# Row maxima of an attention stage on half the array's rows, two heads at a time

## Chip, cores and metric

One core of a Trainium2 chip runs the program. The metric is the device time of one execution in microseconds, the median of several runs. TensorE's full clock is 2.4 GHz.

## What is computed

One step of a streaming encoder layer: a projection of 2048 prompt rows and 64 sample rows, a convolution branch, a sparse attention branch, and an output projection. The change touches the attention alone:

```python
logits = jnp.einsum('bqhgd,bqkhd->bqhgk', qg, k_sel) * (HEAD_DIM ** -0.5)   # HEAD_DIM = 64
logits = jnp.where(valid[:, :, None, None, :], logits + bias, -jnp.inf)
p = jax.nn.softmax(logits, axis=-1)
o = jnp.einsum('bqhgk,bqkhd->bqhgd', p, v_sel)
```

There are 16 query heads in 4 groups of 4 (`GROUP = 4`), each group with one key/value head of 64 channels. The softmax subtracts a per-query maximum before the exponential; any value close to the true maximum gives the same result, since it cancels.

## The kernel before

Stages run one after another with a barrier between: setup, row projections, gates and key selection, attention, branches, output. The attention stage works through 68 *units*: 4 groups x 17 query tiles (16 prompt tiles of 128 queries, one sample tile of 64), the tiles in the order 0, 15, 1, 14, ..., 16. Tile t of the prompt sees 128(t + 1) keys; the sample tile 1088. A unit's keys are taken in blocks of 128, two blocks to a *pair*, and a pair is one *step* (308 steps with work, of `plan.steps`).

`AttentionPlan` writes the order out by hand. Step s issues on TensorE, in program order: the scores of pair s (`scores(j, k)` for its two blocks: L1682 with stacked high and low parts of the keys, L1685 with 65 rows, for the last two blocks of a unit two bias products L1692, then the mask product L1694), the values of pair s - 2 (`values`: L1713, L1714, L1715 for each block), and between these the *row maxima* `largest(u, h, c)` (L1741) of a unit that is several steps ahead. Row maxima are taken for each head h of the unit and each chunk c of up to 512 keys, one matmul each of 128 queries by the chunk, in plain numbers 688 of them. `todo` holds the 0 to 4 chunks that the plan placed in this step; one is issued after each of `scores(j, 0)`, `scores(j, 1)`, `values(v, 0)`, `values(v, 1)`. The items go head by head, all chunks of head 0 first. At a unit's end come the shift (L1750), and transposes of the results (L1759, L1768).

A chunk's result goes to one of three PSUM banks, used in turn (`ring`, `RING = 3`); `ring_free` makes TensorE wait until VectorE has read the one three places back. VectorE adds mask or bias row and takes the maximum (L1867), and after the step's chunks splits the exponentials of the step's pair (L1912), which ScalarE made (L1813, L1814). The last chunk of a head needs a biased row made by GpSimd (`nears`, L1653 and L1654) in one of two buffers, freed when the head two before has been read. GpSimd also splits each unit's queries into high and low parts (L1634, L1636) and prepares the next group's keys between heads 1 and 2 of units 8 to 12 of a group (`group_values`, `group_keys`, `group_high`, `group_bias`).

Operands. `qhi[u]` holds the high parts of the queries twice, on rows 0 to 63 and 64 to 127. `kst[g]` holds the high parts of the keys on rows 0 to 63 and the low parts (key minus high part) on rows 64 to 127. `k2[g]` holds the high parts of the keys again on rows 0 to 63 and ones on row 64. L1682 multiplies `kst` by `qhi` over 128 rows, L1685 `k2` by the queries' low parts over 65 rows. L1741 uses the same `kst` and `qhi` over 128 rows, so it contracts high query by high and low key. For group 0 the parts are made by ScalarE (L1796, L1798; `k2` by L1802) and VectorE (L1845, L1847, through `ktmp0`); for later groups by GpSimd (L1611, L1612, L1614 through `ktmp`, L1621).

Of the kernel before, what the change touches and what calls it, by code (L numbers as in the profile page):

```python
# [15 lines left out]
F32 = mybir.dt.float32  # L16
F32R = mybir.dt.float32r
# [3 lines left out]
ALU = mybir.AluOpType  # L21
# [4 lines left out]
P = 128  # L26
# [8 lines left out]
HEADS, KV, HD = 16, 4, 64  # L35
GROUP = HEADS // KV
# [1312 lines left out]
class AttentionPlan:  # L1349
# [7 lines left out]
    def __init__(self):  # L1357
        self.units = [(g, t) for g in range(KV) for t in self.TILES]
        self.blocks = [-(-keys_of(t)[1] // P) for _, t in self.units]
        self.first, self.pairs = [], []  # L1360
        for u, n in enumerate(self.blocks):
            self.first.append(len(self.pairs))
            self.pairs += [(u, list(range(b, min(b + 2, n)))) for b in range(0, n, 2)]
        self.last = self.first[1:] + [len(self.pairs)]
        self.last = [n - 1 for n in self.last]

        items = [(u, h, c) for u in range(len(self.units)) for h in range(GROUP) for c in range(len(self.chunks(u)))]
        latest, step, room = [], None, 0
        for u, h, c in reversed(items):
            due = self.first[u] - 3  # L1370
            if step is None or due < step:
                step, room = due, self.MOST
            elif room == 0:
                step, room = step - 1, self.MOST
            room -= 1
            latest.append(step)
        latest.reverse()
        self.begin = latest[0] - 2
        placed, step, count = [], self.begin, 0
        for item, by in zip(items, latest):  # L1380
            u = item[0]
            opens = max(self.last[u - 3] + 1, min(self.last[u - 3] + 3, self.first[u] - 7)) if u >= 3 else self.begin
            while step < opens or (step < by and count >= (3 if step % 3 == 0 else 2)):
                step, count = step + 1, 0
            assert step <= self.first[u] - 3
            placed.append((step,) + item)
            count += 1
        self.end = len(self.pairs) + self.LAG + 4
        self.steps = range(self.begin, self.end)
        self.chunks_at = {s: [x[1:] for x in placed if x[0] == s] for s in self.steps}  # L1390
        done = [max(x[0] for x in placed if x[1] == u) for u in range(len(self.units))]
        at = lambda when: {s: [u for u, w in enumerate(when) if w == s] for s in self.steps}
        self.negate_at = at(done)
        self.shift_at = at([s + 1 for s in done])
        self.copy_at = at([n + self.LAG for n in self.last])
        self.rows_at = at([n + self.LAG + 1 for n in self.last])
        self.cols_at = at([n + self.LAG + 2 for n in self.last])

        count = len(self.units)
        self.queries_at = at([self.last[u - 5] + 1 if u >= 5 else self.begin for u in range(count)])  # L1400
        self.gates_at = at([self.last[u - 3] + self.LAG + 3 if u >= 3 else self.begin for u in range(count)])
        self.store_at = at([n + self.LAG + 3 for n in self.last])
        per = len(self.TILES)
        self.group_at = {self.last[per * (g - 1) + 3] if g else self.begin: g for g in range(KV)}

        self.slot, turns = {}, []
        for s in self.steps:
            turns += [("max",) + x for x in self.chunks_at[s]] + [("shift", u) for u in self.shift_at[s]]
            for key in ([("max",) + x for x in self.chunks_at[s]] + [("rows", u) for u in self.rows_at[s]]
                        + [("cols", u) for u in self.cols_at[s]]):  # L1410
                self.slot[key] = len(self.slot)
            turns += [("rows", u) for u in self.rows_at[s]] + [("cols", u) for u in self.cols_at[s]]
        self.turn = {key: n for n, key in enumerate(turns)}
        self.former = {key: turns[n - self.RING] for n, key in enumerate(turns) if n >= self.RING}
# [27 lines left out]
def attention_stage(nc, mem, x, out, scr, masks):  # L1442
# [12 lines left out]
    with ExitStack() as ctx:  # L1455
# [24 lines left out]
        zs, ident4, ident_r = parts[41:43], parts[43], parts[44]  # L1480
        mx, rinv = parts[45:47]
        plo = [nc.alloc_sbuf_tensor_at(f"at_plo{i}", [P, 2, 512], F32R, offset=mem.at[f"at{22 + i}"]) for i in range(3)]
        ktmp = nc.alloc_sbuf_tensor_at("at_ktmp", [P, KPAD // 2], F32R, offset=mem.at["at7"])
        st = [mem.psum[0][:, k * 1024:(k + 1) * 1024].rearrange("p (b n) -> p b n", b=2) for k in range(2)]
        acc, ring = mem.bank(4), [mem.bank(5 + k) for k in range(plan.RING)]

# [4 lines left out]
        s_neg, s_zp, s_aux, s_acc, s_ri, s_gate = (sem(n) for n in ("neg", "zp", "aux", "acc", "ri", "gate"))  # L1491
        POOL_SET, DVE_SET = 4, 5
        low = slice(HD, P)
        s_k2, s_pad, s_front, s_brow, s_fhi = (sem(n) for n in ("k2", "pad", "front", "brow", "fhi"))
        FRONT = KPAD // 2
        ktmp0 = nc.alloc_sbuf_tensor_at("at_ktmp0", [P, KPAD], F32R, offset=mem.at["at22"])
        block = ctx.enter_context(nc.Block())

        def bank(key):
            return ring[plan.turn[key] % plan.RING]  # L1500
# [83 lines left out]
        def _(pool):  # L1584
# [20 lines left out]
            def group_keys(g, c):  # L1605
                b = g % 2
                pool.wait_ge(s_near, GROUP * (NTL * (g - 1) + 9 + c) + 2)
                if c == 0:
                    pool.wait_ge(s_k, 32 * (g + 1))
                cols = slice(c * (KPAD // 2), (c + 1) * (KPAD // 2))  # L1610
                nc.gpsimd.tensor_copy(k2[b][0:HD, cols], kst[b][0:HD, cols].bitcast(F32))  # L1611
                nc.gpsimd.tensor_copy(ktmp[low, :], kst[b][low, cols].bitcast(F32)).then_inc(s_ktmp, 1)  # L1612
                pool.wait_ge(s_ktmp, 4 * g + 2 * c + 1)
                nc.gpsimd.tensor_tensor(kst[b][low, cols], kst[b][low, cols].bitcast(F32), ktmp[low, :].bitcast(F32), ALU.subtract).then_inc(s_ktmp, 1)  # L1614
                pool.wait_ge(s_ktmp, 4 * g + 2 * c + 2)

            def group_high(g):
                b = g % 2
                pool.wait_ge(s_near, GROUP * (NTL * (g - 1) + 11) + 2)
                pool.wait_ge(s_ktmp, 4 * g + 4)  # L1620
                nc.gpsimd.tensor_copy(kst[b][0:HD, :], kst[b][0:HD, :].bitcast(F32)).then_inc(s_kst, 1)  # L1621
                pool.wait_ge(s_kst, g + 1)

            def group_bias(g):
# [42 lines left out]
        def _(pe):  # L1667
            def scores(j, k):
# [8 lines left out]
                dst = st[j % 2][:, k, 0:n]  # L1677
                if k == 0 and j >= 2:
                    pe.wait_ge(s_phi, j - 1)
                if j == 0 and k == 0:  # L1680
                    pe.wait_ge(s_k2, 1)
                nc.tensor.matmul(dst, kst[g % 2][:, keys], qhi[u % 3][:, 0:n], start=True, stop=False)  # L1682
                if j == plan.first[u] and k == 0:
                    pe.wait_ge(s_aux, u + 1)
# [41 lines left out]
            def largest(u, h, c):  # L1726
# [4 lines left out]
                if h == 0 and c == 0:  # L1731
# [4 lines left out]
                    if u == 1 or u and u % NTL == 0:  # L1736
# [1 line left out]
                        pe.wait_ge(s_ktmp, 4 * g + 4)  # L1738
                ring_free(("max", u, h, c))
                at = h * plan.queries(u)  # L1740
                nc.tensor.matmul(bank(("max", u, h, c))[:, 0:w], qhi[u % 3][:, at:at + P], kst[g % 2][:, key0:key0 + w],  # L1741
                                 start=True, stop=True).then_inc(s_rp, 1)

            def shift(u):

# [26 lines left out]
            for s in plan.steps:  # L1772
                j, v = plan.pair(s), plan.pair(s - plan.LAG)
                todo = list(plan.chunks_at[s])
                for k in range(2):
                    if j is not None and k < len(pairs[j][1]):
                        scores(j, k)
                    if todo:
                        largest(*todo.pop(0))
                for k in range(2):  # L1780
                    if v is not None and k < len(pairs[v][1]):
                        values(v, k)
                    if todo:
                        largest(*todo.pop(0))
                for u in plan.shift_at[s]:
                    shift(u)
                for u in plan.rows_at[s]:
# [5 lines left out]
        def _(act):  # L1793
            nc.scalar.preload_act_table(ACT.Exp)
            act.wait_ge(s_front, 32)
            nc.scalar.copy(kst[0][0:HD, 0:FRONT], kst[0][0:HD, 0:FRONT].bitcast(F32)).then_inc(s_fhi, 1)  # L1796
            act.wait_ge(s_k, 32)
            nc.scalar.copy(kst[0][0:HD, FRONT:KEYS], kst[0][0:HD, FRONT:KEYS].bitcast(F32)).then_inc(s_kst, 1)  # L1798
            act.wait_ge(s_fhi, 1)
            act.wait_ge(s_kst, 1)  # L1800
            act.wait_ge(s_pad, 1)
            nc.scalar.copy(k2[0][0:HD, :], kst[0][0:HD, :].bitcast(F32)).then_inc(s_k2, 1)  # L1802
            act.wait_ge(s_set, POOL_SET + DVE_SET)
            for s in plan.steps:
                j = plan.pair(s)
# [23 lines left out]
        def _(dve):  # L1829
# [8 lines left out]
            for c in range(2):  # L1838
# [3 lines left out]
                else:  # L1842
                    dve.wait_ge(s_pad, 2)
                    dve.wait_ge(s_k, 32)
                nc.vector.tensor_copy(ktmp0[low, cols], kst[0][low, cols].bitcast(F32)).then_inc(s_ktmp, 1)  # L1845
                dve.wait_ge(s_ktmp, 2 * c + 1)
                nc.vector.tensor_tensor(kst[0][low, cols], kst[0][low, cols].bitcast(F32), ktmp0[low, cols].bitcast(F32), ALU.subtract).then_inc(s_ktmp, 1)  # L1847
            nc.vector.memset(k2[1][HD:VW, :].bitcast(F32), 1.0).then_inc(s_set, 1)  # L1848
            dve.wait_ge(s_set, POOL_SET + DVE_SET)

# [639 lines left out]
```

## Time and profile before

| | |
|---|---|
| median of 3 runs | 3624.35 us (3620.21 to 3627.34) |
| profiled execution | 3627.55 us, its span 3625.3 us |
| PE (TensorE matmul) busy | 3405.5 us, 94% |
| PEld (weight loads) busy | 2912.9 us, 80% |
| DVE (VectorE) busy | 2689.1 us, 74% |
| ACT (ScalarE) busy | 1436.1 us, 40% |
| POOL (GpSimd) busy | 1136.2 us, 31% |
| L1741, matmul | 688, 336.1 us busy, mean 499 ns |
| mean granted TensorE clock | 0.972 of full speed |

The first row maximum starts at 1880.4 us, the first scores (L1682) at 1904.9, the last at 2979.4. Busy times of matmuls are modelled: a matmul is displayed from its start until its last result is out, so neighbours overlap in the display and a matmul's duration is more than its share of the engine's time. The spacing of starts tells that share. PEld is a row of its own because a weight load can run beside a matmul. "128*65" are active rows and columns of the array, "128x512" the moving operand.

### The profile page before, as it was taken

The page shows a single profiled execution, that of the slowest core. Times are in us where ns is not written, and L with a number is a line of the kernel's source. Part 1 is how long each engine was busy: PE and PEld are TensorE (multiplying, and loading weights), DVE is VectorE, ACT ScalarE, POOL GpSimd, SP SyncE. Part 2 cuts the span into 40 slices and gives each one's busy share as a digit, 9 for nine tenths or more (in the row PEclk, how much of TensorE's full clock was granted, in tenths as well). Part 3 has the DMA queues.
Part 4 walks back from the last instruction along what each step waited for, and adds up shares of the span by engine and source line. Part 5 has one row for each costly group of instructions (what it writes and reads, how often), then busy time and mean ns, then how long its engine had stood idle before and what let it go on. Part 6 is the DMA issues. An engine that isn't in the chain of part 4 may idle for free. (4 is left out here: it accounts for less than half of the span.)

```text
span 3625.3 us, 49208 instructions
## 1 busy us (share of the span) xinstructions
PE 3405.5 (94%) x18839; PEld 2912.9 (80%) x18839; DVE 2689.1 (74%) x4109; ACT 1436.1 (40%) x1774; POOL 1136.2 (31%) x897
## 2 busy tenths in 40 slices
PE   5988999999999899999969999999999999989998
PEld 1888788999999899999956666666566669988887
DVE  1432788889899879999967888887887765667443
ACT  2210666988810000010015555555555650234121
POOL 2222111453335000000023734733733424654200
PEclk9999998999999999999979999999999999999999
DMA  8185437455554633454443113113111106667443
GB/s 295 42 235 201 133 107 169 163 169 175 182 183 167 249 141 133 166 178 161 144 121 75 31 33 73 33 33 70 27 33 38 32 28 224 197 211 254 136 141 118
DMA packets 386299, 480.18 MB, mean 132 GB/s; under 512 B 49086, under 2 KB 307278, under 8 KB 385617
## 3 DMA queue, kind: packets, MB, share of 16 engines
q1 hardware_dynamic: 321041, 269.39, 25.5%
q10 hardware_dynamic: 54976, 171.17, 13.5%
q0 software_dynamic: 10112, 37.49, 2.6%
q8 instruction: 90, 1.47, 0.2%
q14 instruction: 80, 0.66, 0.1%
HBM read 296.97 MB, written 187.02 MB: 133 GB/s over the span
## 5 line engine op out<-in xcount | busy, mean ns | idle before, releaser
L1069 PE MATMUL psum<-ha,gt 128*128 128x352 f32 x8136 | 1354.8, 325 | 11.0 <-DVE gq_lo L1277 7.2
L1069 PEld LDWEIGHTS psum<-ha,gt 128*128 128x128 f32 x8136 | 1325.3, 189 | 15.4 <-issue 9.5
L1340 DVE SCALAR_TENSOR_TENSOR cv<-cv,vecs,cv 128x1056 f32<-128x1056 f32 (+1 forms) x480 | 598.8, 1326 | 0.0
L1912 DVE TENSOR_TENSOR at_plo<-at,at 128x1024 fp32r<-128x1024 f32 (+2 forms) x308 | 426.3, 1384 | 153.2 <-ACT at L1814 151.5
L1813 ACT ACTIVATE at<-psum 128x1024 f32<-128x1024 f32 (+2 forms) x308 | 293.2, 952 | 439.8 <-PE psum L1694 439.7
L663 PE MATMUL psum<-br,br 128*128 128x352 f32 x2304 | 388.5, 330 | 31.5 <-DVE br L2273 16.5
L663 PEld LDWEIGHTS psum<-br,br 128*128 128x128 f32 x2304 | 381.7, 192 | 35.9 <-issue 18.3
L1741 PE MATMUL psum<-at,at 128*128 128x512 f32 (+5 forms) x688 | 336.1, 499 | 53.0 <-DVE at L1848 24.4
L737 DVE TENSOR_SCALAR_CACHE_REDUCE gl<-gt,gl 128x1792 bf16<-128x1792 f32 (+8 forms) x263 | 337.7, 1350 | 1.2
L1654 POOL TENSOR_TENSOR at<-at,cv 128x256 f32<-128x256 f32 (+2 forms) x272 | 216.9, 801 | 384.3 <-DVE at L1867 380.3
L1190 ACT ACTIVATE gt<-psum 128x1056 f32<-128x1056 f32 x80 | 84.0, 1050 | 618.4 <-PE psum L1069 597.0
L708 ACT ACTIVATE gl<-gt,gl 128x2048 bf16<-128x2048 f32 (+6 forms) x224 | 314.0, 1404 | 15.9 <-DVE gl L753 12.5
L1046 POOL TENSOR_TENSOR gt<-gt,ones 128x1024 fp32r<-128x1024 f32 x60 | 123.7, 2061 | 601.0 <-PE psum L1069 593.3
L1814 ACT ACTIVATE at<-psum 128x1024 fp32r<-128x1024 f32 (+2 forms) x308 | 290.8, 944 | 0.0
L1867 DVE CUSTOM_DVE_ANT_0 at<-psum,cv 128x512 bf16<-128x512 f32 (+4 forms) x416 | 231.3, 577 | 37.9 <-PE psum L1741 35.6
L1682 PE MATMUL psum<-at,at 128*128 128x512 f32 (+1 forms) x580 | 247.6, 427 | 0.0
L1713 PE MATMUL psum<-at,at 128*65 128x512 f32 (+1 forms) x580 | 235.6, 406 | 6.3 <-ACT at L1826 3.6
L1685 PE MATMUL psum<-at,at 65*128 65x512 f32 (+1 forms) x580 | 227.2, 392 | 0.0
L1715 PE MATMUL psum<-at_plo,at 128*65 128x512 f32 (+1 forms) x580 | 225.2, 388 | 0.0
L1694 PE MATMUL psum<-at,cv 128*128 128x512 bf16 (+1 forms) x580 | 224.8, 388 | 0.0
L1714 PE MATMUL psum<-at,at 128*65 128x512 f32 (+1 forms) x580 | 224.6, 387 | 0.0
L1292 DVE SCALAR_TENSOR_TENSOR gt<-gt,wi,gt 128x768 f32<-128x768 f32 (+10 forms) x168 | 188.2, 1127 | 33.0 <-ACT gt L1239 25.0
(253 smaller groups left out, 4635.7 us busy)
## 6 DMA issues: line engine op xcount, KB each, us to landing
scratch_ws<-gt SPq DMA_DIRECT2D x112, 512.0 KB, 4.0
gt<-scratch_ws ACTq DMA_DIRECT2D x110, 512.0 KB, 4.9
gt<-in_w_in_dram SPq DMA_DIRECT2D x60, 512.0 KB, 5.7
scratch_gm<-gt ACTq DMA_DIRECT2D x32, 528.0 KB, 3.0
br<-scratch_gm ACTq DMA_DIRECT2D x32, 528.0 KB, 3.7
scratch_m<-br POOLq DMA_DIRECT2D x32, 528.0 KB, 5.9
at<-scratch_q SPq DMA_DIRECT2D x128, 128.0 KB, 2.8
su<-in_ada_w_dram SPq DMA_DIRECT2D x6, 2048.0 KB, 22.9
```

What stands on the lines that cost most here:

```text
L663: last = self.nc.tensor.matmul(self.psum[b][:, j, 0:W // 3], w[b][:, c, :], a[:, c, j * (W // 3):(j + 1) * (W // 3)], start=(c == 0 and k ...
L708: nc.scalar.activation(junks[(done + k) % 2][:, 0:keys_of(t)[1]], part_of(scores, t), ACT.Sign, bias=cells["candidate"][:, j:j + 1].bitcas ...
L737: nc.vector.tensor_scalar(junks[k % 2][:, 0:keys_of(t)[1]], part_of(scores, t), threshold[:, j:j + 1].bitcast(F32), None, compare, ALU.add ...
L1069: return nc.tensor.matmul(of[:, j, 0:W // 3], part[:, c, :], a[:, c, j * (W // 3):(j + 1) * (W // 3)], start=(c == 0 and k == 0), stop=(c ...
L1340: ins = nc.vector.scalar_tensor_tensor(to[:, 0:width], mine[:, k_:k_ + width], tap, to[:, 0:width], ALU.mult, ALU.add)
L1682: nc.tensor.matmul(dst, kst[g % 2][:, keys], qhi[u % 3][:, 0:n], start=True, stop=False)
L1713: nc.tensor.matmul(acc[0:VW, 0:n], vst[g % 2][:, v, 0, :], phi[j % 3][:, k, 0:n], start=(b == 0), stop=False)
L1741: nc.tensor.matmul(bank(("max", u, h, c))[:, 0:w], qhi[u % 3][:, at:at + P], kst[g % 2][:, key0:key0 + w], start=True, stop=True).then_inc ...
L1813: nc.scalar.activation(prob[j % 3][:, 0:len(mine), 0:n], src, ACT.Exp)
L1814: nc.scalar.activation(phi[j % 3][:, 0:len(mine), 0:n], src, ACT.Exp).then_inc(s_phi, 1)
L1867: nc.vector.tensor_tensor_reduce(out=junk[r % 2][:, 0:w], in0=bank(("max", u, h, c))[:, 0:w], in1=other, scale=1.0, scalar=LOWEST, op0=ALU ...
L1912: nc.vector.tensor_tensor(plo[j % 3][:, 0:len(mine), 0:n], prob[j % 3][:, 0:len(mine), 0:n], phi[j % 3][:, 0:len(mine), 0:n].bitcast(F32), ...
```

## The change

Row maxima contract over 64 rows. Even heads use rows 0 to 63 (`qhi` and `k2`), odd heads rows 64 to 127 (`qhi` and `kst`), both with the high parts of the keys alone. For that `kst` is turned round: low parts on rows 0 to 63, high parts on rows 64 to 127; `k2` is written directly by the first copy of the split, and the temporaries, ScalarE's copy L1802 with its wait, and one GpSimd copy in each of `group_keys` go away. The items are ordered two heads at a time (chunk 0 of heads 0 and 1, chunk 1 of both, ...), the plan gives steps of 4 or 2 in place of 3 or 2, and `two_heads` issues two at once: the first two items of a step after `scores(j, 0)`, the others after `values(v, 0)`.

```diff
-        items = [(u, h, c) for u in range(len(self.units)) for h in range(GROUP) for c in range(len(self.chunks(u)))]
+        items = [(u, h + k, c) for u in range(len(self.units)) for h in range(0, GROUP, 2) for c in range(len(self.chunks(u))) for k in range(2)]
...
-            while step < opens or (step < by and count >= (3 if step % 3 == 0 else 2)):
+            while step < opens or (step < by and count >= (4 if step % 6 == 0 else 2)):
...
@@ GpSimd, group_keys and group_high
-                nc.gpsimd.tensor_copy(k2[b][0:HD, cols], kst[b][0:HD, cols].bitcast(F32))
-                nc.gpsimd.tensor_copy(ktmp[low, :], kst[b][low, cols].bitcast(F32)).then_inc(s_ktmp, 1)
+                nc.gpsimd.tensor_copy(k2[b][0:HD, cols], kst[b][0:HD, cols].bitcast(F32)).then_inc(s_ktmp, 1)
                 pool.wait_ge(s_ktmp, 4 * g + 2 * c + 1)
-                nc.gpsimd.tensor_tensor(kst[b][low, cols], kst[b][low, cols].bitcast(F32), ktmp[low, :].bitcast(F32), ALU.subtract).then_inc(s_ktmp, 1)
+                nc.gpsimd.tensor_tensor(kst[b][0:HD, cols], kst[b][0:HD, cols].bitcast(F32), k2[b][0:HD, cols].bitcast(F32), ALU.subtract).then_inc(s_ktmp, 1)
...
-                nc.gpsimd.tensor_copy(kst[b][0:HD, :], kst[b][0:HD, :].bitcast(F32)).then_inc(s_kst, 1)
+                nc.gpsimd.tensor_copy(kst[b][low, :], kst[b][low, :].bitcast(F32)).then_inc(s_kst, 1)
...
@@ TensorE
-                if j == 0 and k == 0:
-                    pe.wait_ge(s_k2, 1)
...
-                nc.tensor.matmul(bank(("max", u, h, c))[:, 0:w], qhi[u % 3][:, at:at + P], kst[g % 2][:, key0:key0 + w],
+                half, keys = (slice(0, HD), k2) if h % 2 == 0 else (low, kst)
+                nc.tensor.matmul(bank(("max", u, h, c))[:, 0:w], qhi[u % 3][half, at:at + P], keys[g % 2][half, key0:key0 + w],
                                  start=True, stop=True).then_inc(s_rp, 1)
+
+            def two_heads(items):
+
+                for item in items:
+                    largest(*item)
...
-                    if todo:
-                        largest(*todo.pop(0))
+                    if k == 0:
+                        two_heads(todo[0:2])
                 for k in range(2):
                     if v is not None and k < len(pairs[v][1]):
                         values(v, k)
-                    if todo:
-                        largest(*todo.pop(0))
+                    if k == 0:
+                        two_heads(todo[2:])
...
@@ ScalarE
-            nc.scalar.copy(kst[0][0:HD, 0:FRONT], kst[0][0:HD, 0:FRONT].bitcast(F32)).then_inc(s_fhi, 1)
+            nc.scalar.copy(kst[0][low, 0:FRONT], kst[0][low, 0:FRONT].bitcast(F32)).then_inc(s_fhi, 1)
...
-            act.wait_ge(s_fhi, 1)
-            act.wait_ge(s_kst, 1)
-            act.wait_ge(s_pad, 1)
-            nc.scalar.copy(k2[0][0:HD, :], kst[0][0:HD, :].bitcast(F32)).then_inc(s_k2, 1)
...
@@ VectorE
-                nc.vector.tensor_copy(ktmp0[low, cols], kst[0][low, cols].bitcast(F32)).then_inc(s_ktmp, 1)
+                nc.vector.tensor_copy(k2[0][0:HD, cols], kst[0][0:HD, cols].bitcast(F32)).then_inc(s_ktmp, 1)
                 dve.wait_ge(s_ktmp, 2 * c + 1)
-                nc.vector.tensor_tensor(kst[0][low, cols], kst[0][low, cols].bitcast(F32), ktmp0[low, cols].bitcast(F32), ALU.subtract).then_inc(s_ktmp, 1)
+                nc.vector.tensor_tensor(kst[0][0:HD, cols], kst[0][0:HD, cols].bitcast(F32), k2[0][0:HD, cols].bitcast(F32), ALU.subtract).then_inc(s_ktmp, 1)
```

## Rows read from the trace of the kernel before

**Rows 1.** Busy time of each engine (count), granted clock, DMA, in three stretches

```profile
62.00:97.00 35.00, 34.50 (x110) 9.05 (x107) 7.67 (x16) 0.22 (x1) 0.00 (x0) 1.00 0.56 204
1880.00:1905.00 25.00, 13.10 (x31) 7.16 (x31) 12.18 (x46) 0.58 (x1) 17.45 (x21) 0.50 0.12 30
1905.00:2980.00 1075.00, 1047.83 (x5063) 674.47 (x5062) 856.28 (x1973) 619.29 (x748) 500.96 (x547) 0.99 0.17 41
```

**Rows 2.** Who waited for whom, 1905 to 2980 us: total, times, longest

```profile
PE psum L1741 <- POOL at L1636: 12.6, 11, 2.2
...
DVE at L1867 <- POOL at L1654: 0.8, 2, 0.4
```

**Rows 3.** Timeline in mid-stage, PE and PEld: start, duration, engine, line, out<-in

```profile
2399.57 0.40 PE L1713 MATMUL psum<-at,at 128*65 128x512 f32 x1
...
2400.26 0.40 PE L1682 MATMUL psum<-at,at 128*128 128x512 f32 x1
2400.26 0.19 PEld L1685 LDWEIGHTS psum<-at,at 65*128 65x128 f32 x1
...
2400.74 0.39 PE L1694 MATMUL psum<-at,cv 128*128 128x512 bf16 x1
...
2400.78 0.50 PE L1741 MATMUL psum<-at,at 128*128 128x320 f32 x1
...
2401.11 0.40 PE L1682 MATMUL psum<-at,at 128*128 128x512 f32 x1
```

**Rows 4.** Groups of L1741 by shape, whole execution: count, busy, mean ns

```profile
L1741 PE MATMUL psum<-at,at 128*128 128x512 f32 x448 | 235.6, 537 | 27.8 <-POOL at L1636 23.7 <-DVE at L1888 2.4 <-DVE at L1867 1.7
...
L1741 PE MATMUL psum<-at,at 128*128 128x128 f32 x64 | 22.4, 361 | 24.6 <-DVE at L1848 24.4
```

**Rows 5.** Timeline around a transpose of 64 active rows

```profile
2181.32 0.41 PE L1759 MATMUL psum<-ident,at 65*128 65x65 f32 x4
...
2181.66 0.20 PEld L1768 LDWEIGHTS psum<-ident,at 64*128 64x128 f32 x2
2181.66 0.34 PE L1768 MATMUL psum<-ident,at 64*128 64x64 f32 x2
2181.92 0.19 PEld L1682 LDWEIGHTS psum<-at,at 128*128 128x128 f32 x1
2181.93 0.50 PE L1682 MATMUL psum<-at,at 128*128 128x512 f32 x1
...
2182.03 0.19 PEld L1685 LDWEIGHTS psum<-at,at 65*128 65x128 f32 x1
2182.26 0.40 PE L1685 MATMUL psum<-at,at 65*128 65x512 f32 x1
```

**Rows 6.** Timeline where the same line has 128 active rows

```profile
2408.01 0.38 PE L1768 MATMUL psum<-ident,at 128*128 128x128 f32 x2
...
2408.11 0.19 PEld L1682 LDWEIGHTS psum<-at,at 128*128 128x128 f32 x1
```

**Rows 7.** Timeline in the setup, around transposes of 2 active rows

```profile
62.31 1.88 PE L359 MATMUL psum<-su,su 128*2 128x512 f32 x4
...
64.12 0.32 PEld L335 LDWEIGHTS psum<-ident,su 2*128 2x128 f32 x4 [0.86 <-issue]
64.12 0.41 PE L335 MATMUL psum<-ident,su 2*128 2x2 f32 x4
...
64.46 0.09 PEld L359 LDWEIGHTS psum<-su,su 128*2 128x2 f32 x2
```

**Rows 8.** Timeline where row maxima run alone, ahead of the first scores

```profile
1895.21 9.02 PE L1741 MATMUL psum<-at,at 128*128 128x512 f32 x15
...
1897.54 0.29 PEld L1741 LDWEIGHTS psum<-at,at 128*128 128x128 f32 x1 [0.32 <-DVE at L1867]
```

**Rows 9.** The page's costliest groups, VectorE: count, busy, mean ns

```profile
L1912 DVE TENSOR_TENSOR at_plo<-at,at 128x1024 fp32r<-128x1024 f32 (+2 forms) x308 | 426.3, 1384 | 153.2 <-ACT at L1814 151.5
...
L1867 DVE CUSTOM_DVE_ANT_0 at<-psum,cv 128x512 bf16<-128x512 f32 (+4 forms) x416 | 231.3, 577 | 37.9 <-PE psum L1741 35.6
```

## What the change will do to the time, predicted before it was run

> **What bounds the kernel now.** The stages of this kernel run one behind the other with a barrier between, so a change in the attention stage counts by what it does to that stage's length. The chain that ended last reaches back only through the output stage and says nothing here. I read the busy time by stretches first: between 1905 and 2980 us (the attention stage once its pipeline is full, 1075.0 us) TensorE is busy 1047.8 us, VectorE 856.3, ScalarE 619.3, GpSimd 501.0, at a granted clock of 0.99 of full speed [rows 1]. TensorE's busy time is modelled, so I checked it against its waits: for another engine the largest sum in that stretch is 12.6 us, in 11 waits for GpSimd's split of a new unit's queries [rows 2], a hundredth of it. Then I read the spacing of starts in the middle of the stage: six matmuls of 512 columns, each with another stationary, start between 2399.57 and 2400.74, 0.234 us apart, and the weight loads are hidden, because a load starts together with the matmul before it (both at 2400.26) [rows 3]. 512 columns at 2.4 GHz (the full clock) take 0.213 us, so a stream of them loses only about 0.01 to 0.02 us on each. TensorE is the bound, by its columns.
>
> The matmul in question is L1741 (row maxima). Its displayed mean is no price: it follows L1694, whose displayed start lies early. The price is read from the starts around it: from L1694 at 2400.74 to L1682 at 2401.11 are 0.37 us for 512 and 320 columns, so L1741 with 320 columns costs 0.37 - 0.235 = 0.135 us, which is 320/2.4 GHz (0.133) and next to nothing [rows 3]. I take w/2.4 + 0.01 us for one. Of the 688, 448 are 512 wide and 64 only 128 [rows 4]; the columns follow from the keys of a head: 128 x (1 + ... + 16) for the prompt tiles and 1088 for the sample, 18,496, and by four heads and four groups 295,936: 123.3 us of streaming and, with 0.01 us each, 130 us of the stage.
>
> **The change part by part.** (1) *What it saves.* The two heads of a pair stand on different halves of the rows. If both stream at once, a pair of width w takes w/2.4 in place of 2w/2.4: 344 pairs, 61.7 us of streaming in place of 123.3, and 344 fewer spacings of 0.01 us. This is the most that can be saved, 65 us.
>
> (2) *What a change between full height and half height costs.* The rows of before have such changes, though not on L1741. At unit ends of the sample tile L1768 transposes with 64 active rows between neighbours of 65 and of 128. Four L1759 spread over 0.41 us, one lasting 0.23, so each streams 0.06 us; the last began at 2181.50 and was through at 2181.56, but L1768's first load starts at 2181.66: 0.10 us in which nothing is loaded. Going back, L1768's second matmul began at 2181.66 + 0.34 - 0.22 = 2181.78 (0.22 us is the duration of one such transpose), was through at 2181.84, and L1682's load starts at 2181.92, 0.08 us later. Its matmul is shown from 2181.93 with 0.50 us where 0.40 is usual, and the next starts at 2182.26, 0.235 us behind a real start of 2182.03: so the load itself is bare for another 0.10 us [rows 5]. From stream end to the next real start: 0.19 to 0.20 us. Where the same L1768 has 128 active rows, L1682's load starts at 2408.11, together with L1768's second matmul, and nothing is lost [rows 6]. The setup shows it again with 2 active rows: four L359 of 0.59 us each cover 1.88 us, so they are 0.43 apart and the last began at 63.60 and was through at 64.03, L335's load starts at 64.12, 0.09 us later; L335's last began at about 64.12 + 0.41 - 0.20 = 64.33, and the load of L359 starts at 64.46, 0.13 us after that start and about 0.10 after its stream [rows 7]. Four such places in the attention stage and five in the setup look alike. I take 0.095 us until a load may start and 0.10 us for the bare load, 0.195 us a change, and each pair has two changes, since L1682, L1685, L1694 and L1713 around it all use more than 64 rows: 0.39 us a pair.
>
> The Trainium skill, page "TensorEngine Tiling (Array Packing)", section Key Properties, says that "changing tiling mode (not just tile) drains the TensorE"; rows 5 and 7 agree, with 0.09 us and then the bare load. By the up to twofold speedup that the same page names for row tiling, without that sentence, the change would be a gain of about 65 us; with it, a loss. That is the rule that speaks against this change.
>
> (3) *The second load of the pair.* No row of before shows two 64-row matmuls on different halves. Bounds: the second load may go beside the first (0 us), or behind it, so that the second head starts 0.10 us after the first (in rows 5 L1685's load starts at 2182.03, 0.11 us after L1682's), or the two heads may not stream together at all (w/2.4 + 0.01 us, on average 0.19). I take 0.10 us, the nearest row, since there is one stream of loads in every row. The page "TensorE: Matmul & The Clock Gate" of the Trainium skill, Part 3, section The mechanism, has matmuls on different row groups start about 4 ns apart; by it the sum below would be about 33 us lower, and no run yet shows which holds.
>
> (4) *The sum for TensorE.* After: 344 x (0.39 + 0.10) + 61.7 = 230 us. Before: 130 us, and 344 x 0.01 for the spacing behind each pair, 133.7 us. Difference 96.6 us. By width, one pair changes by 0.46 - w/2.4: +0.25 us at 512, +0.41 at 128; no width gains. Ten pairs carry nothing: those of the first two units, which run before any scores. There L1741 stands alone, 15 within 9.02 us (0.60 us each), with loads that wait 0.3 us each for VectorE to free one of the three banks [rows 8], and pairs next to each other change no height. They were counted with 8 x 0.25 + 2 x 0.41 = 2.8 us. Left: 93.8 us.
>
> (5) *What longer steps absorb.* A step (two blocks of keys) is now 1075/308 = 3.49 us and becomes 3.8. GpSimd has as much longer to split the next unit's queries, so of the 12.6 us that TensorE waits for it [rows 2] some goes: 11 waits, 0.3 to 0.5 us each, 4 us; bounds 0 and 12.6.
>
> (6) *VectorE and the ring.* It needs for a step 2.33 passes of 0.58 + 0.08 us and one L1912 of 1.38 us [rows 9], 2.9 us of 3.49, and the count is unchanged. The new placement gives steps of 4 and 2 items in place of 3 and 2, in pairs back to back with three banks. In a step of 4 VectorE needs 4.0 us; TensorE then needs twelve matmuls of 0.23 and two pairs of 0.70, 4.2 us: still the later. The second head of a pair waits for the bank two reads back; the pairs stand about 2 us apart, so VectorE has read the first by then. The last chunks of heads 0 and 1 now come together, and GpSimd's biased rows (L1654) for the next unit come free later; VectorE waits for them 0.8 us now in all [rows 2]. I take 0; if each of the 16 one-chunk units behind a long one waited 0.7 us for one such row, 11 us, part of it hidden.
>
> (7) *The edits in the key preparation.* ScalarE's copy L1802 and the wait before the first scores go; both were over 26 us before the first scores, 0. GpSimd loses six copies of 64x1600 (about 2 us each, 12 us of an engine that is 47% busy); the split L1847 moves to the other half of the rows with the same shape. L1741 starts behind L1848's memset as before, which is unchanged. No queue gets a new DMA and no engine a new wait. 0 us.
>
> Sum: 3627.55 (profiled execution: span 3625.3 and 2.25 around it) + 93.8 - 4 = 3717.3. The median of the runs shown is 3.2 us below the profiled one, so 3714.
>
> **The rivals.** *A: the changes of height are cheap, and it is faster.* The loads in rows 5 and 7 that start late all carry a semaphore wait, so the 0.09 us could be the wait and not the height; then two heads for one stream saves 65 us, or 31 if the second load stays bare: 3560 to 3593. Mechanism: loads go ahead as in rows 3; place: each of 688 changes; it decides once a change costs under (65 - 34)/688 = 0.05 us. Against it: what the waits wait for differs (ring, queries, setup copies), the delay is the same 0.08 to 0.10 us, and loads with waits in rows 3 and 6 have none. 12%. *B: no net change.* A change at 0.05 us with the second load bare; no row is near. 3%: 3617 to 3631. *C: the clock falls.* The stage is at 0.99 now, but the stretch before it, where single L1741 stand with gaps of 0.3 us [rows 8], ran at 0.50, that is 1.2 GHz; the setup with its short gaps of L335 ran at 1.00 [rows 1]. Gaps of 0.2 us twice a pair are nearer to the latter. If the stage's mean fell to 0.93, 1165 us would grow by some 6%, 70 us: 3785. 7%. *D: it doesn't do what it says, the heads stream one after the other.* Each pair then costs w/2.4 + 0.01 in place of 0.10 extra: +30.7 us, 3745; inside the range.
>
> **How the numbers follow.** The forecast with its bounds 78%: D on top gives 3745, with one more clock dip and the 11 us of (6) 3760; the low end takes the second load at 0 (-34 us) and one bare load in each pair hidden in the drain (-34): 3646. The range 3646 to 3760 is this case's own and holds a little under 8 in 10; the rest is A and B below and C above, so it is also the range given. Predicted 3714 us. What a measurement of this kernel can tell from no change is 0.2%, 7 us. Faster 12%, same 3%, slower 85%.
>
> **What would show it.** Right: in the changed kernel L1741's load starts about 0.09 us after the stream before it has ended and not with it; from the matmul before a pair of width 512 to the one behind it the starts lie 0.23 + 0.70 us apart; the stage grows to about 1165 us while VectorE's busy time stays at 856; TensorE's streaming falls and its idle time grows. The second head's start, 0.10 us behind the first, settles (3). Wrong: loads of L1741 that start with the matmul before (A), a granted clock under 0.97 in the stage (C), or waits of TensorE for VectorE or GpSimd that grow beyond 10 us, which would mean that the ring of three banks or the biased rows bind.

## The result, and the profile after

The changed kernel takes 3688.86 us (median, 3677.77 to 3696.30) against 3622.28 us of the kernel before on the same chip: ratio 1.0179, 95% interval 1.0162 to 1.0196, 67 us slower. The profiled execution spans 3681.8 us, 56.5 more than before; the attention stage, from its first row maximum to its last transpose, grew by 62 us (1873.3 to 3038.9 against 1880.4 to 2983.8), and the stages around it differ by 6 us the other way. They do so from run to run: in the traces below the first row maximum starts between 1871.0 and 1880.7 us.

The busy time of each engine from 1905 us until the stage is through:

```profile
1905.00:3040.00 1135.00, 1110.22 (x5064) 621.50 (x5063) 841.20 (x1972) 618.23 (x747) 472.35 (x533) 0.99 0.16 39
```

Set beside the third line of [rows 1], VectorE and ScalarE are busy no longer than before (841 and 618 us against 856 and 619), and the granted clock is the same 0.99. TensorE's weight loads take 53 us less, in the main since the two loads of a pair of L1737 overlap; its matmuls' modelled busy time grew with the stage. The profile's groups of VectorE, which answer to [rows 9], last no longer than before (1355 ns against 1384, and 578 against 577). The idle time ahead of L1909 grew from 153 to 231 us, that ahead of L1864 fell from 38 to 32:

```profile
L1909 DVE TENSOR_TENSOR at_plo<-at,at 128x1024 fp32r<-128x1024 f32 (+2 forms) x308 | 417.3, 1355 | 230.6 <-ACT at L1811 229.8
...
L1864 DVE CUSTOM_DVE_ANT_0 at<-psum,cv 128x512 bf16<-128x512 f32 (+4 forms) x416 | 224.2, 578 | 31.9 <-PE psum L1737 30.1
```

How a pair stands in the stream is the main reading (timeline of the changed kernel, PE and PEld; L1677, L1680, L1689, L1708, L1709 are the L1682, L1685, L1694, L1713, L1714 of before, L1737 is L1741; "x2" is two instructions shown as one line):

```profile
2399.68 0.39 PE L1689 MATMUL psum<-at,cv 128*128 128x512 bf16 x1
2400.00 0.19 PEld L1737 LDWEIGHTS psum<-at,at 64*128 64x128 f32 x2 [0.23 <-issue]
2400.00 0.50 PE L1737 MATMUL psum<-at,at 64*128 64x512 f32 x2
...
2400.43 0.13 PEld L1708 LDWEIGHTS psum<-at,at 128*65 128x65 f32 x1 [0.25 <-DVE at_plo L1909]
2400.44 0.45 PE L1708 MATMUL psum<-at,at 128*65 128x512 f32 x1
...
2400.72 0.39 PE L1709 MATMUL psum<-at,at 128*65 128x512 f32 x1
...
2402.58 0.39 PE L1689 MATMUL psum<-at,cv 128*128 128x512 bf16 x1
...
2402.90 0.19 PEld L1737 LDWEIGHTS psum<-at,at 64*128 64x128 f32 x2 [0.23 <-issue]
2402.90 0.50 PE L1737 MATMUL psum<-at,at 64*128 64x512 f32 x2
...
2403.33 0.19 PEld L1677 LDWEIGHTS psum<-at,at 128*128 128x128 f32 x1 [0.24 <-issue]
2403.33 0.50 PE L1677 MATMUL psum<-at,at 128*128 128x512 f32 x1
...
2403.67 0.40 PE L1680 MATMUL psum<-at,at 65*128 65x512 f32 x1
```

L1689 starts at 2402.58 and has streamed its 512 columns by 2402.79; the pair's load starts at 2402.90, 0.11 us later, where in [rows 3] a load starts with the matmul before it. Both heads lie within 0.50 us: 0.10 of bare load and 0.40, the duration of one matmul of 512 columns. They stream together. The pair is through at about 2403.00 + 0.21 = 2403.21, L1677's load starts at 2403.33 and is bare for another 0.10, and L1680 follows at 2403.67. From L1689 to L1680 are 1.09 us; the same with two row maxima of full height is 0.92, the median of 135 such places in pairs_full_height (below). The first pair, followed by L1708 with its load of 65 columns, costs 1.04.

Such a place in pairs_full_height, here with two row maxima of 128 columns, has no late load: the pair's loads start with L1689, L1677's load follows them, and from L1689 to L1680 are 0.69 us. In the changed kernel the same place takes 0.92 by the median of 24.

```profile
2402.39 0.39 PE L1689 MATMUL psum<-at,cv 128*128 128x512 bf16 x1
2402.39 0.42 PEld L1737 LDWEIGHTS psum<-at,at 128*128 128x128 f32 x2
2402.43 0.53 PE L1737 MATMUL psum<-at,at 128*128 128x128 f32 x2
...
2402.73 0.19 PEld L1677 LDWEIGHTS psum<-at,at 128*128 128x128 f32 x1
...
2403.08 0.40 PE L1680 MATMUL psum<-at,at 65*128 65x512 f32 x1
```

### The profile page after: what moved, and what is told of

It reads as the page before. It is cut to its first block and busy times, and to the rows that moved or that the text cites. A ratio compares the mean times of both kernels' runs of the same rounds, so it can differ in the third digit from the quotient of the medians.

```text
span 3681.8 us, 49200 instructions
## 1 busy us (share of the span) xinstructions
PE 3466.6 (94%) x18839; PEld 2858.2 (78%) x18839; DVE 2688.0 (73%) x4109; ACT 1433.7 (39%) x1773; POOL 1113.6 (30%) x891
## 5 line engine op out<-in xcount | busy, mean ns | idle before, releaser
L1909 DVE TENSOR_TENSOR at_plo<-at,at 128x1024 fp32r<-128x1024 f32 (+2 forms) x308 | 417.3, 1355 | 230.6 <-ACT at L1811 229.8
L1651 POOL TENSOR_TENSOR at<-at,cv 128x256 f32<-128x256 f32 (+2 forms) x272 | 200.0, 746 | 429.8 <-DVE at L1864 429.6
L1708 PE MATMUL psum<-at,at 128*65 128x512 f32 (+1 forms) x580 | 280.3, 483 | 4.6 <-ACT at L1823 2.9
L1677 PE MATMUL psum<-at,at 128*128 128x512 f32 (+1 forms) x580 | 271.9, 469 | 0.0
L1864 DVE CUSTOM_DVE_ANT_0 at<-psum,cv 128x512 bf16<-128x512 f32 (+4 forms) x416 | 224.2, 578 | 31.9 <-PE psum L1737 30.1
L1737 PE MATMUL psum<-at,at 64*128 64x512 f32 (+5 forms) x688 | 181.3, 471 | 50.0 <-DVE at L1845 24.2
L1680 PE MATMUL psum<-at,at 65*128 65x512 f32 (+1 forms) x580 | 227.2, 392 | 0.0
L1709 PE MATMUL psum<-at,at 128*65 128x512 f32 (+1 forms) x580 | 225.1, 388 | 0.0
L1689 PE MATMUL psum<-at,cv 128*128 128x512 bf16 (+1 forms) x580 | 224.7, 387 | 0.0
```

Of the source, the lines that this page charges most:

```text
L1680: nc.tensor.matmul(dst, k2[g % 2][0:VW, keys], q2[u % 3][0:VW, 0:n], start=False, stop=False)
L1708: nc.tensor.matmul(acc[0:VW, 0:n], vst[g % 2][:, v, 0, :], phi[j % 3][:, k, 0:n], start=(b == 0), stop=False)
L1909: nc.vector.tensor_tensor(plo[j % 3][:, 0:len(mine), 0:n], prob[j % 3][:, 0:len(mine), 0:n], phi[j % 3][:, 0:len(mine), 0:n].bitcast(F32), ...
```

## The experiments

All ratios are against the kernel before in the same session.

| kernel | median, us | ratio | 95% interval |
|---|---|---|---|
| the changed kernel | 3688.86 | 1.0179 | 1.0162 to 1.0196 |
| pairs_full_height | 3638.81 | 1.0042 | 1.0027 to 1.0058 |
| full_height_one_by_one | 3624.24 | 1.0004 | 0.9994 to 1.0015 |
| layout_only | 3621.01 | 0.9989 | 0.9979 to 0.9998 |
| pairs_before_values | 3670.81 | 1.0129 | 1.0113 to 1.0144 |
| pairs_same_half | 3744.83 | 1.0335 | 1.0314 to 1.0356 |
| half_height_one_by_one | 3820.82 | 1.0542 | 1.0524 to 1.0561 |
| all_of_a_step_together | 3714.14 | 1.0244 | 1.0228 to 1.0260 |
| small_128_rows | 3671.82 | 1.0131 | 1.0102 to 1.0160 |
| small_64_rows | 3874.60 | 1.0691 | 1.0660 to 1.0722 |
| two_small_64_rows | 3946.56 | 1.0889 | 1.0858 to 1.0921 |

**Height against order.** The first experiment gives the row maxima their full height back and leaves the rest:

```diff
-                half, keys = (slice(0, HD), k2) if h % 2 == 0 else (low, kst)
+                half, keys = slice(0, P), kst
```

> The changed kernel with its order, plan and operand layout, but every row maximum contracts over all 128 rows again. It separates the height of the array from the order. Theory (each of the 688 changes between full and half height costs 0.107 us until a load may start and up to 0.105 us of bare load, against one stream saved a pair): without changes of height the stage is as before, 3622 us within 7. Rival (issuing in pairs, steps of 4 and 2, biased rows two at a time cost the time through the ring of three banks): about 3680, with TensorE's waits for VectorE and GpSimd grown by tens of us.

It took 3638.81 us. So the height accounts for 50 us of the 67, but my 3622 within 7 was wrong: 17 us come from the order. The waits of the row maxima's loads show where, first in pairs_full_height, then in the kernel before (waits in the stage: total, times, longest):

```profile
PEld psum L1737 <- DVE at L1864: 17.3, 43, 1.2
...
PEld psum L1737 <- DVE at L1885: 10.3, 8, 2.4
...
PEld psum L1737 <- POOL at L1633: 8.2, 7, 3.0
...
PEld psum L1737 <- DVE at L1897: 5.3, 11, 1.6
```

```profile
PEld psum L1741 <- POOL at L1636: 16.4, 12, 2.6
...
PEld psum L1741 <- DVE at L1888: 6.0, 10, 1.7
...
PEld psum L1741 <- DVE at L1867: 3.5, 7, 1.1
...
PEld psum L1741 <- DVE at L1900: 1.3, 4, 0.6
```

Loads that wait for VectorE to read a bank (L1864, L1885, L1897, the L1867, L1888, L1900 of before) went from 3.5 + 6.0 + 1.3 = 11 us to 17.3 + 10.3 + 5.3 = 33 us, those for GpSimd from 16 to 8. The next run asks which part of the order does it; beside the edit above it issues one at a time again:

```diff
-                    if k == 0:
-                        two_heads(todo[0:2])
+                    if todo:
+                        largest(*todo.pop(0))
...
-                    if k == 0:
-                        two_heads(todo[2:])
+                    if todo:
+                        largest(*todo.pop(0))
```

> The changed kernel's item order and plan (steps of 4 or 2), at full height, but one row maximum at each of the four places of a step. Against pairs_full_height (+0.42% over the kernel before) it undoes the issuing in pairs alone. Theory (two row maxima back to back need two of three banks at once, so TensorE waits for VectorE's reads; their loads waited 33 us for VectorE there against 11 in the kernel before): most of the 17 us goes, about 3625, within 4 of the kernel before. Rival (the order of the heads and the steps of 4 and 2 cost it): as pairs_full_height, 3638.

3624.24 us, ratio 1.0004: the head order and the steps of 4 and 2 cost nothing that can be told. Issuing two at once costs 15 us (3638.81 less 3624.24; 14 by the two ratios), and the 2 or 3 us that are left of the 17 lie within the intervals. The loads of L1737 wait 3.9 us for the row maxima's reads in place of 17.3, and 15.5 us for VectorE in all (3.9, 7.9 and 3.7) in place of 33:

```profile
PEld psum L1737 <- POOL at L1633: 8.4, 7, 3.0
...
PEld psum L1737 <- DVE at L1885: 7.9, 9, 1.7
...
PEld psum L1737 <- DVE at L1864: 3.9, 6, 0.7
```

**The layout alone** has the items, the plan's 3 and 2, the places and the full height of before, and of the change only the new key layout:

> The kernel before in order, plan, places and height, with only the new layout: key low parts on rows 0 to 63, no temporaries, ScalarE's and GpSimd's extra copies gone. Theory (all of that was hidden): 3622, within 4. Rival (the shorter GpSimd work lets the query splits come earlier, for which TensorE waits 12.6 us in the kernel before): up to 10 us faster, 3612.

3621.01 us, ratio 0.9989, interval 0.9979 to 0.9998: what it gives is at the edge of what can be told from nothing. TensorE still waits 8.2 us for the query splits where it waited 12.6 [rows 2], so the rival's 10 us did not come. It is the only version here with a ratio below 1, and I would keep it only for its simpler code.

**Do the halves stream together?** Both heads on the same half:

```diff
-                half, keys = (slice(0, HD), k2) if h % 2 == 0 else (low, kst)
+                half, keys = slice(0, HD), k2
```

> The changed kernel with both heads of a pair on rows 0 to 63 (query high parts by key high parts, the same product for both), in the same order. It prices the halves streaming together. Theory: the number of changes of height is the same, but the second stream comes behind the first: w/2.4 + 0.01 us a pair, 148,000 columns, +62 + 3 us against the changed kernel, about 3754. Rival (the two halves don't run beside each other in the changed kernel, their starts 3 ns apart being only a display): no change against it, 3689.

3744.83 us, 56 above the changed kernel where I expected 65. The timeline of this run:

```profile
2401.01 0.39 PE L1689 MATMUL psum<-at,cv 128*128 128x512 bf16 x1
...
2401.33 0.29 PEld L1737 LDWEIGHTS psum<-at,at 64*128 64x128 f32 x2 [0.23 <-issue]
2401.33 0.73 PE L1737 MATMUL psum<-at,at 64*128 64x512 f32 x2
...
2401.99 0.19 PEld L1677 LDWEIGHTS psum<-at,at 128*128 128x128 f32 x1 [0.37 <-issue]
```

Two heads take 0.73 us here and 0.50 on different halves. The gain of running beside each other is real, 0.23 us a pair of 512 columns, and the changed kernel has it.

**The price of a change of height.** The single row maxima at half height, with the issue edit shown above and the operands of the change:

> The changed kernel with its operands on half the rows, but one row maximum at each of the four places of a step, as before, and none beside another. Theory: each of some 670 maxima now pays two changes of height alone: 0.107 + 0.105 + w/2.4 + 0.107 + 0.06 to 0.105 us against w/2.4 + 0.01 in the kernel before, 0.38 us x 670 = +255 us, about 3875 us. Rival (a change of height costs nothing and the loss has another cause): as before, 3622.

```profile
2401.95 0.39 PE L1689 MATMUL psum<-at,cv 128*128 128x512 bf16 x1
2402.27 0.18 PEld L1737 LDWEIGHTS psum<-at,at 64*128 64x128 f32 x1 [0.23 <-issue]
2402.27 0.44 PE L1737 MATMUL psum<-at,at 64*128 64x384 f32 x1
...
2402.64 0.19 PEld L1677 LDWEIGHTS psum<-at,at 128*128 128x128 f32 x1 [0.19 <-issue]
...
2402.97 0.40 PE L1680 MATMUL psum<-at,at 65*128 65x512 f32 x1
```

Around one head of 384 columns stand the same 0.11 us ahead of each load and the same bare loads, 1.02 us from L1689 to L1680. The whole took 3820.82 us, 197 more than full_height_one_by_one, which has the same order and issues the same way; that is 0.29 us for each of 688, where I had expected 255 us in all. The direction and the mechanism hold, the size was too high by a quarter. The two traces, place by place, show where: from the matmul ahead of a row maximum to the second one behind it takes 0.39 us more in front of L1677 (1.09 against 0.69, 135 places of 512 columns each) and 0.34 in front of L1708 (1.03 against 0.69). The median of all 638 places is 0.345, since 28 places hold two row maxima and pay once: 220 us. The sum over them is 201 us, as some waits that stood there became shorter.

The next three take the price out of this kernel's work: a small matmul ahead of each row maximum of the kernel before, its result overwritten.

```diff
+                nc.tensor.matmul(bank(("max", u, h, c))[:, 0:64], qhi[u % 3][0:HD, at:at + P], kst[g % 2][0:HD, key0:key0 + 64], start=True, stop=True)
                 nc.tensor.matmul(bank(("max", u, h, c))[:, 0:w], qhi[u % 3][:, at:at + P], kst[g % 2][:, key0:key0 + w],
```

(`0:P` in place of both `0:HD` in the control; the line twice in the last.)

> The kernel before, with a matmul of 64 columns over 128 rows put ahead of each of the 688 row maxima, into the bank that the row maximum then overwrites. It is the control of the next one. Every theory: the small one costs its load of 128 columns, 0.107 us, in some 668 places: +71 us, about 3693.

> The same small matmul over rows 0 to 63 alone; the row maxima stay at 128 rows. Theory (a change of height costs 0.107 us of drain and a bare load): 0.107 + 0.105 + 0.027 + 0.107 + 0.105 = 0.45 us in 668 places, +301 us against the kernel before, about 3923, 230 over the control. Rival (no price on the change): as the control, 3693.

> Two such small matmuls over rows 0 to 63, one behind the other, ahead of each row maximum. Theory (the price is on the change of height, not on a matmul at half height): the second adds its load, 0.107 us, +71 us against one small matmul, about 3994. Rival (each matmul at half height pays): +301 us more, about 4224.

Against 3625.19 us in that session: +47, +249 and +321 us. The control came cheaper than 71, though at 149 places between L1694 and L1685 with 512 columns the small matmul adds 0.11 us by the median (0.80 against 0.69), as expected; what else became shorter was not followed. The small one at half height costs 203 us more than the control, 0.3 us for two changes (1.11 against 0.80 at the same places), and a second one behind it only 72 us, 0.10 each: its load. Both kernels have the same order and the same waits, and only the rows of the small matmul differ. The price is on the change, not on the matmul at half height.

**What follows the pair.** A change of one figure moves the first pair of a step behind the scores of both blocks:

```diff
                     if j is not None and k < len(pairs[j][1]):
                         scores(j, k)
-                    if k == 0:
+                    if k == 1:
                         two_heads(todo[0:2])
```

> The changed kernel with the first pair of a step issued after the scores of both blocks instead of after the first block, so that what follows is nearly always a values product with a load of 65 columns in place of 128. Theory: a bare load of 65 columns is 0.06 us against 0.105, so a pair followed by L1708 costs 0.045 to 0.057 us less than one followed by L1677; some 230 pairs move, -10 to -13 us against the changed kernel, about 3676. Rival (the cost is the drain alone, or the waits around it): no change, 3689.

3670.81 us, 18 below the changed kernel, more than the 10 to 13 expected. Some 230 pairs now have the load of 65 columns behind them, at 1.04 in place of 1.09 us each (12 us); the waits of the pair's loads for VectorE fell too, from 27.6 + 8.9 to 19.4 + 4.0 us. Against that the second pair of a step now comes sooner after the first: its 83 places grew by 5 us, while the 250 of the first pair shrank by 21. How much of the 21 is the shorter load and how much the waits was not separated.

**Sharing the price.** With all items of a step together the 86 steps of 4 change height twice, not four times (L1862 is L1864 here):

```diff
-                    if k == 0:
-                        two_heads(todo[0:2])
+                    if k == 1:
+                        two_heads(todo)
...
-                    if k == 0:
-                        two_heads(todo[2:])
```

> The changed kernel with all items of a step (2 in 172 steps, 4 in 86) issued together between scores and values, so that the 86 steps of 4 pay two changes of height instead of four. It tests whether the price can be shared. Against pairs_before_values (3671): 86 x 0.31 us = 27 us less, 3644, if nothing else binds. Theory: the fourth item needs the bank of the first, which VectorE has to read first (0.17 us until the result is there, 0.69 us of read, less 0.2 of streaming), about 0.8 us in each of the 86 steps, +69 us: about 3713. Rival (VectorE's reads are hidden): 3644.

```profile
PEld psum L1737 <- DVE at L1862: 73.3, 83, 1.7
...
PE psum L1737 <- DVE at L1862: 43.3, 74, 1.5
```

3714.14 us, 43 more than pairs_before_values, and near the 3713 of the theory: 83 loads wait 73 us for VectorE's read, about one in each step of 4. Three banks hold one pair and a half, so the fourth head stands still while the array is idle.

No version beat the kernel before clearly. One change of height and back costs about 0.3 us net, one pair saves 0.21 us at best, so by this estimate at least two pairs have to share it, and they need four banks or a reader that keeps up. No run here had that.

## Why the prediction came out as it did

The kernel became slower by the mechanism that I gave, and the time lies in the range; the sum was 92 us over the median before, the measured 67. From the first scores to the last the stage grew by 62 us (1074.5 to 1136.6), where I had expected 90. By its steps:

- What bounds the kernel: held. VectorE's busy time did not grow, the clock stayed, the time came in TensorE's stream. Rival A, that the delay belongs to semaphore waits, fell with L1677's load behind the pair, which waits for no semaphore and is 0.11 to 0.12 us late, and with small_64_rows against small_128_rows, whose waits are the same; B and C with the time and the clock of 0.99.
- (1) The stream saved: held, priced at 56 us by pairs_same_half against the 62 of the columns.
- (2) A change of height: held in the stream (0.11 us and 0.10 of bare load, predicted 0.095 and 0.10; a change and back 0.39 us in front of L1677 with 512 columns, predicted 0.39). One detail was missed: I took the bare load behind a pair as 0.10 us throughout, while in front of L1708 it is a load of 65 columns and 0.06 us; in about 100 of the places that is 4 us.
- (3) **The second load of the pair: failed.** I took 0.10 us a pair, 34 us, from the loads of rows 5, which stood on the same rows of the array. It is 0: the displayed starts of the two heads are 0.003 to 0.004 us apart in 271 of the 333 pairs of the stage's stream, and both end within 0.50 us. The lower bound was the value. The Trainium skill, page "TensorE: Matmul & The Clock Gate", Part 3, section The mechanism, says about 4 ns; the trace agrees.
- (4) The price by width: +0.25 us at 512 and +0.41 at 128 were forecast, both with the 0.10 of (3). Measured are 0.17 and 0.23. At 128 more is missing than (3), because two full-height row maxima of 128 columns do not hide their loads: they cost more before than the w/2.4 + 0.01 us each that I took. Few pairs are that narrow, so it comes to 2 or 3 us.
- (5) Absorbed waits: the waits for the query splits went from 12.6 to 4.8 us, but those for VectorE grew more, which belongs to the next point.
- (6) **VectorE and the ring: failed.** I took 0, with 11 us for the biased rows. The biased rows cost nothing (VectorE waits 0.6 us for them), but two row maxima back to back wait for the banks: 15 us by pairs_full_height against full_height_one_by_one. I compared average times of a step, where a pair needs two of three banks at one moment. The waits of L1737's loads for VectorE are 39 us in the changed kernel (27.6, 8.9 and 2.5) where they were 11, which is one of the signs of a wrong step that I had named.
- (7) Key preparation: held, layout_only is within 0.2%.
- Rival D was in the range and is excluded.

From the 90 us: without (3) 34 less, with (6) 15 more, with the short loads 4 less gives 67, against 67 measured. That it meets so closely is chance, since (4), (5) and the waits of the changed kernel itself are left out of it. The forecast was near in part because two errors went against each other.

The waits in the changed kernel that belong to (5) and (6):

```profile
PEld psum L1737 <- DVE at L1864: 27.6, 75, 0.7
...
PEld psum L1737 <- DVE at L1885: 8.9, 9, 2.3
...
PE psum L1737 <- POOL at L1633: 4.8, 3, 2.7
...
PEld psum L1737 <- DVE at L1897: 2.5, 3, 1.1
...
DVE at L1864 <- POOL at L1651: 0.6, 2, 0.4
```

## What to carry to other kernels

Count how often TensorE changes between matmuls of up to 64 and of more rows before counting what two halves side by side save: here a change and back cost 0.3 us net in a full stream, more than a pair of 512 columns saved. Look for such a change in the trace of any kernel as a weight load that starts late and stays bare. And when work is issued in bursts, check the buffers at the moment of the burst and not by the average of a step: here two of three banks at once cost 15 us that the same work spread out did not.

## What the hardware showed that I had not expected

The weight load of the second head costs nothing when it goes to the other half of the rows, though loads on the same rows stand 0.10 us one behind the other (0.11 us between the loads of L1682 and L1685 in [rows 5]): one head alone between L1689 and L1680 takes as long as two (1.02 us at 384 columns, where a pair of 384 takes 1.03 by the median of 29). The loads' own rows show it as well, 0.19 us for two on different halves and 0.29 for two on the same half.
